# Encoder layer on eight cores: x and weights laid out in long rows, and another order of work at the front

**Trace summary.** The page is one execution under the profiler, slowest core; times in us unless marked ns, Lnnn a source line. Parts: engine busy times, 40 slices in busy tenths (PEclk is TensorE's granted clock), DMA queues, the critical chain, the costliest instruction groups (busy, mean ns, idle before and its releaser), DMA issues.

```text
span 1298.5 us, 29074 instructions; the slowest of 8 cores (1286.5 to 1298.5 us)
## 1 busy us (share of the span) xinstructions
PE 1210.3 (93%) x9744; PEld 586.2 (45%) x9744; DVE 840.6 (65%) x1646; ACT 693.5 (53%) x1029; POOL 290.5 (22%) x411
## 2 busy tenths in 40 slices
PE   1799899999999999999999999999999999999745
PEld 0344354444444454444444454444444454444322
DVE  4415385867768585867768585867768585866463
ACT  2334565646556465646556565656557565645431
POOL 5001122212222122212222122212213122212230
PEclk9999899999999999999999999999999999999878
DMA  8993233344342433344352433344343433324112
GB/s 186 179 149 93 54 101 115 86 147 118 131 135 99 127 105 114 86 147 118 130 135 99 129 104 114 86 147 119 130 135 99 130 102 115 86 82 118 66 66 97
DMA packets 87328, 148.62 MB, mean 114 GB/s; under 512 B 7440, under 2 KB 53776, under 8 KB 87184
## 3 DMA queue, kind: packets, MB, share of 16 engines
q1 hardware_dynamic: 75168, 138.90, 35.7%
q0 software_dynamic: 12016, 7.87, 4.9%
HBM read 85.66 MB, written 33.55 MB: 92 GB/s over the span
## 4 chain that ended last, share of the span: by engine, by line
PE 90%; DVE 3%; DMA 3%; ACT 2%; issue 2%; POOL 0%; SPq 0%; DVEq 0%; POOLq 0%; ACTq 0%
PE ps L361 38%; PE ps L495 17%; PE ps L412 9%; PE ps L462 9%; PE ps L431 5%; PE ps L442 4%; PE ps L369 4%; PE ps L403 2%; DMA sb_XT<-xT 2%; PE ps L451 1%; DVE sb_XN L725 1%; PE ps L474 1%; PE ps L390 1%; DVE sb_XTOK L827 1%; ACT sb_XSQ L547 1%
## 5 line engine op out<-in xcount | busy, mean ns | idle before, releaser
L361 PE MATMUL ps<-sb_XN,sb_Wp 128*128 128x512 bf16 x2248 | 523.5, 383 | 11.6 <-DVE sb_XN L725 11.5
L361 PEld LDWEIGHTS ps<-sb_XN,sb_Wp 128*128 128x128 bf16 x2248 | 211.5, 98 | 260.7 <-issue 27.7
L589 ACT ACTIVATE sb_PT<-ps 128x1024 bf16<-128x1024 f32 x188 | 191.8, 1020 | 87.8 <-PE ps L431 87.5
L892 POOL TENSOR_TENSOR sb_MA<-sb_TO,sb_SGA 128x256 bf16<-128x256 f32 x128 | 103.5, 808 | 406.0 <-DVE sb_TO L777 402.9
L763 DVE TENSOR_TENSOR sb_PT<-sb_PT,sb_ET 128x1024 bf16<-128x1024 bf16 x192 | 130.4, 700 | 39.6 <-ACT sb_PT L589 39.6
L495 PE MATMUL ps<-sb_Wo,sb_MTA 128*128 128x512 bf16 x512 | 135.4, 388 | 16.0 <-POOL sb_MTC L883 9.2
L639 ACT ACTIVATE sb_TH<-sb_XTOK 128x1024 bf16<-128x1024 f32 x64 | 67.5, 1055 | 126.9 <-DVE sb_XTOK L827 126.4
L495 PE MATMUL ps<-sb_Wo,sb_MTC 128*128 128x512 bf16 x512 | 133.3, 383 | 0.0
L758 DVE SCALAR_TENSOR_TENSOR sb_HB<-sb_TH,ps 128x512 bf16<-128x512 f32 x68 | 46.7, 687 | 121.8 <-PE ps L361 100.9
L462 PE MATMUL ps<-sb_R,sb_DG 128*32 128x512 bf16 x2048 | 122.3, 380 | 1.7 <-DVE sb_XTOK L827 1.7
L412 PE MATMUL ps<-sb_Wp,sb_XN 128*128 128x512 bf16 x512 | 118.2, 379 | 0.0
(11 more groups left out here) (88 smaller groups left out, 1398.3 us busy)
## 6 DMA issues: line engine op xcount, KB each, us to landing
sb_R<-sb_HB SPq DMA_DIRECT2D x256, 135.0 KB, 3.2
sb_XTOK<-xtok SPq DMA_DIRECT2D x64, 512.0 KB, 3.6
y<-sb_XTOK SPq DMA_DIRECT2D x64, 512.0 KB, 2.7
sb_XT<-xT SPq DMA_DIRECT2D x15, 2048.0 KB, 9.3
sb_Wp<-w_in POOLq DMA_DIRECT2D x11, 512.0 KB, 32.5
sb_XT<-xT SPq DMA_DIRECT2D x2, 1024.0 KB, 10.5
sb_R<-xT SPq DMA_DIRECT2D x1, 2048.0 KB, 18.1
sb_Wo<-w_out POOLq DMA_DIRECT2D x4, 512.0 KB, 29.2
```

Source lines behind the costliest of these rows:

```text
L361: m = t.matmul(P, lhsT=Wp[:, kc, c0:c0 + 128], rhs=XN[:, kc, x0:x0 + 512], start=(kc == 0), stop=(kc == KC - 1))
L589: a.activation(out=PT[:, i % 2, kb, :, :], in_=PSA[:, b:b + 2, :], func=AF.Exp, scale=0.125, bias=kbias[:, kcol:kcol + 1] if edge else 0.0 ...
L892: g.tensor_tensor(out=MA[:, i % 2, 256 * h:256 * h + 256], in0=TO[:, h, :], in1=SGA[:, i, 256 * h:256 * h + 256], op=ALU.mult).then_inc(s_ ...
```

**Starting point.**

| what | value |
|---|---|
| time before, median of 3 | 1294.54 us (1294.51 to 1519.74) |
| profiled execution | 1300.04 us |
| its span on the slowest core (core 6) | 1298.5 us |
| spans of the eight cores | 1286.5 to 1298.5 us |
| mean granted TensorE clock of core 6 | 0.979 of full speed |
| TensorE matmul busy | 1210.3 us, 93% |
| VectorE, ScalarE, GpSimd busy | 65%, 53%, 22% |
| TensorE busy, 200 to 300 us | 100.00 of 100 us |
| TensorE busy, 0 to 10, 10 to 20, 20 to 30 us | 0.00, 0.52, 3.15 us |
| TensorE busy, 60 to 70 us | 5.15 us, granted clock 0.66 |
| TensorE busy, 80 to 90 us | 7.66 us, granted clock 1.00 |
| TensorE busy, 100 to 150 us | 42.82 of 50 us |

**Computes.**

```python
h = rms_norm(x, norm_g)
proj = h @ w_in                      # 1024 -> 2816
q, k, v, g_attn, u_conv, g_conv = jnp.split(proj, SPLITS, axis=-1)
attn = windowed_gqa(q, k, v, sink)   # 8 heads x 64, 2 kv heads, |t-s| <= 128, ALiBi
conv = conformer_conv(u_conv, ...)   # GLU, depthwise conv (31), LayerNorm, SiLU
mix = jnp.concatenate([attn * jax.nn.silu(g_attn), conv * jax.nn.silu(g_conv)], axis=-1)
y = rms_norm(x + mix @ w_out, final_g)
```

**Modification.** Seven things are changed together.

- x is laid out on the host in 17 units, in each of which a partition's part is one row of 16 KB; before, it was read in 8 pieces of 2 KB (1 KB for the halos).
- Of the halos, x comes in four loads of two chunks of 128 channels each, with a semaphore for each, and ScalarE squares a pair as soon as it is there. They are issued ahead of the four constants that GpSimd's diagonal matrices and VectorE's identity need.
- The weights are stored in slices, each contiguous in a partition both in HBM and in SBUF; the gate's 512 columns are one slice, so there are ten loads and not eleven.
- The scaled halos go to X0, in the place of PT (the probabilities), and not to XN. Scaling unit 1 then waits for no projection of unit 0, and the first exponential waits for the last projection of unit 0.
- TensorE sums the squares of unit 1 ahead of the first projection, spreads unit 1's inverse root after k and v of the halos, and takes the GLU pairs of the halos after that; VectorE scales unit 1 ahead of the halos' `gu`.
- The exponentials of the ALiBi masks (`et`) move from the first list to the third on ScalarE, and from the second to the third on VectorE.
- The loads of the output weights move to the first list of GpSimd.

```diff
 PE_FIRST = (
     "ss0@4 ss1 ss2 ss3",
-    "rb@3 k@0 v@1 gl0@2 gv0@5 gl1@6 gv1@7 ss0@4 ss1 ss2 ss3 gl2@0 gv2@1 gl3@2 gv3@5",
-    "rb@3 k@6 v@7 gl0@0 gv0@1 gl1@2 gv1@5 gl2@6 gv2@7 gl3@0 gv3@1 ss0@4 ss1 ss2 ss3 q0@2 q1@5 q2@6 q3@7 "
+    "rb@3 ss0@4 ss1 ss2 ss3 k@0 v@1 rb+1@6 gl0@2 gv0@5 gl1@7 gv1@0 gl2@1 gv2@2 gl3@5 gv3@3",
+    "k@7 v@0 gl0@1 gv0@2 gl1@5 gv1@3 ss0@4 ss1 gl2@7 gv2@0 ss2 ss3 gl3@1 gv3@2 q0@5 q1@3 q2@6 q3@7 "
     "ga0@0 ga1@1 ga2@2 ga3@5 gc0@0 gc1@1 gc2@2 gc3@3")
 ACT_FIRST = (
-    "sq0 sq1 sq2 sq3 et",
+    "sq0 sq1 sq2 sq3",
     "sq0 sq1 sq2 sq3 ke ve gt0 gt1 gt2 gt3",
-    "ke ve sink gt0 sq0 gt1 sq1 gt2 sq2 gt3 sq3 qe0 qe1 qe2 qe3 gat0 gat1 gat2 gat3 gct0 gct1 gct2 gct3")
+    "sq0 sq1 ke ve et sink gt0 gt1 sq2 sq3 gt2 gt3 qe0 qe1 qe2 qe3 gat0 gat1 gat2 gat3 gct0 gct1 gct2 gct3")
 DVE_FIRST = (
     "rstd",
-    "xn0 xn1 xn2 xn3 xs+1 et gu0 gu1 rstd gu2 gu3",
-    "xn0 xn1 xn2 xn3 gu0 gu1 gu2 gu3 half rstd gad0 gad1 gad2 gad3 gcd0 gcd1 gcd2 gcd3")
+    "xn0 xn1 xn2 xn3 rstd xs+1 xn0+1 xn1+1 xn2+1 xn3+1 gu0 gu1 gu2 gu3",
+    "et gu0 gu1 gu2 half gu3 rstd gad0 gad1 gad2 gad3 gcd0 gcd1 gcd2 gcd3")
 POOL_FIRST = (
-    "w0 w1 w2 w3 w4 w5 w6 w7 w8 w9 w10",
-    "w11 w12 w13 w14",
+    "w0 w1 w2 w3 w4 w5 w6 w7 w8 w9 w10 w11 w12 w13",
+    "",
     "")
 SP_FIRST = (
-    "ldt ldt+1 c",
+    "ldt b ldt+1 c",
     "",
     "ldt R")
...
-    xT_d = din("xT", [2, 128, KC, SEGT])
+    xT_d = din("xT", [17, 128, KC * 512])
...
-    win_d = din("w_in", [11, 128, 256 * KC])
+    win_d = din("w_in", [128, KC * PW])
...
+    slices = [(256 * n, 256) for n in range(7)] + [(1792, 512), (2304, 256), (2560, 256)]
...
+        X0 = PT[:, :, :, :, :].rearrange("p a b c d -> p (a b c d)")[:, 0:KC * 512].rearrange("p (k c) -> p k c", k=KC)
+
         def x_of(u):
             return XR if u == 1 else XT
 
+        def xn_of(u, kc, c0, n):
+
+            return X0[:, kc, c0 - 128:c0 - 128 + n] if u == 0 else XN[:, kc, c0:c0 + n]
+
+        def weight(kc, c0, n):
+            for first, width in slices:
+                if first <= c0 < first + width:
+                    at = KC * first + kc * width + c0 - first
+                    return Wp[:, at:at + n]
...
                 elif kind == "ldt":
                     if x == 0:
-                        h.dma_start(out=XT[:, :, 0:256], in_=xT_d[1, :, :, 0:256]).then_inc(s_xt, 16)
-                        h.dma_start(out=XT[:, :, 256:512], in_=xT_d[0, :, :, 0:256]).then_inc(s_xt, 16)
+                        for p in range(4):
+                            h.dma_start(out=XT[:, 2 * p:2 * p + 2, :].rearrange("p k c -> p (k c)"),
+                                        in_=xT_d[0, :, 1024 * p:1024 * p + 1024]).then_inc(s_x0[p], 16)
...
@@ scalar_program, kind "sq"
                     p = ix[0]
-                    if p == 0:
+                    if x == 0:
+                        a.wait_ge(s_x0[p], 16)
+                    elif p == 0:
                         if x == 1:
                             a.wait_ge(s_xr, 16)
                         else:
-                            a.wait_ge(s_xt, 16 * (x + 1) if x else 32)
+                            a.wait_ge(s_xt, 16 * (x - 1))
@@ scalar_program, kind "ex"
                     if x == 0 and i == 0 and kb == 0:
                         a.wait_ge(s_const["kb"], 16)
+
+                        filled(a, last_proj[0])
+                        a.wait_ge(s_xsh, 2)
@@ vector_program, kind "xn"
                         if x:
                             v.wait_ge(s_xsh, x + 1)
+                        if x >= 2:
                             filled(v, last_proj[x - 1])
                         filled(v, rb)
                     P = PS[use[rb][0]]
                     for kc in range(2 * ix[0], 2 * ix[0] + 2):
-                        o = v.scalar_tensor_tensor(out=XN[:, kc, 128:640], in0=x_of(x)[:, kc, :], scalar=ng[:, kc:kc + 1], in1=P,
+                        o = v.scalar_tensor_tensor(out=xn_of(x, kc, 128, 512), in0=x_of(x)[:, kc, :], scalar=ng[:, kc:kc + 1], in1=P,
                                                    op0=ALU.mult, op1=ALU.mult)
@@ pool_program, kind "w"
                     if x == 0:
-                        g.wait_ge(s_xt, 32)
+                        for p in range(4):
+                            g.wait_ge(s_x0[p], 16)
                     elif x == 5:
                         g.wait_ge(s_xr, 16)
-                    elif x == 11:
-                        g.wait_ge(s_xt, 48)
-                    if x < 11:
-                        g.dma_start(out=Wp[:, :, 256 * x:256 * x + 256],
-                                    in_=win_d[x, :, :].rearrange("p (k c) -> p k c", k=KC)).then_inc(s_w[x], 16)
+                    elif x == 10:
+                        g.wait_ge(s_xt, 16)
+                    if x < 10:
+                        first, width = slices[x]
+                        g.dma_start(out=Wp[:, KC * first:KC * (first + width)],
+                                    in_=win_d[:, KC * first:KC * (first + width)]).then_inc(s_w[x], 16)
...
```

More of the change, by code:

```diff
@@ L166, in build_nc @@
             last_proj[x] = (kind, x, ix)
-    first_use = {("k", 0, ()): (0,), ("q", 1, (0,)): (5,), ("q", 1, (2,)): (6,), ("ga", 1, (0,)): (7, 8),
-                 ("gc", 1, (0,)): (9,), ("gc", 1, (2,)): (10,), ("oa", 0, (0,)): (11, 12, 13, 14)}
+    slices = [(256 * n, 256) for n in range(7)] + [(1792, 512), (2304, 256), (2560, 256)]
+    first_use = {("k", 0, ()): (0,), ("q", 1, (0,)): (5,), ("q", 1, (2,)): (6,), ("ga", 1, (0,)): (7,),
+                 ("gc", 1, (0,)): (8,), ("gc", 1, (2,)): (9,), ("oa", 0, (0,)): (10, 11, 12, 13)}
     first_use.update({("gl", 0, (c,)): (c + 1,) for c in range(4)})
@@ L192, in sem @@
             return st.enter_context(nc.semaphore("s_" + name))
-        Wp = sb("Wp", [128, KC, PW], BF16)
+        Wp = sb("Wp", [128, KC * PW], BF16)
         Wo = sb("Wo", [128, KC, D], BF16)
@@ L256, in build_nc @@
         s_const = {n: sem("c_" + n) for n in ("ng", "dww", "cvec", "kb", "id", "id32", "sink", "fg")}
-        s_w = [sem("w%d" % i) for i in range(15)]
+        s_w, s_x0 = [sem("w%d" % i) for i in range(14)], [sem("x0_%d" % i) for i in range(4)]
         s_memset, s_iota, s_dg = sem("memset"), sem("iota"), sem("dg")
@@ L303, in sync_program @@
         def sync_program(h):
-            for n, dst, src in (("dww", dww, dww_d.rearrange("p a b -> p (a b)")), ("id32", id32, id32_d),
-                                ("id", identf, ident_d), ("ng", ng[:], ng_d)):
-                h.dma_start(out=dst, in_=src).then_inc(s_const[n], 16)
             for kind, x, ix, _ in sp_walk:
-                if kind == "c":
+                if kind == "b":
+                    for n, dst, src in (("dww", dww, dww_d.rearrange("p a b -> p (a b)")), ("id32", id32, id32_d),
+                                        ("id", identf, ident_d), ("ng", ng[:], ng_d)):
+                        h.dma_start(out=dst, in_=src).then_inc(s_const[n], 16)
+                elif kind == "c":
                     for n, dst, src in (("cvec", cvec[:], cvec_d), ("kb", kbias[:], kbias_d),
@@ L314, in sync_program @@
                     if x == 0:
-                        h.dma_start(out=XT[:, :, 0:256], in_=xT_d[1, :, :, 0:256]).then_inc(s_xt, 16)
-                        h.dma_start(out=XT[:, :, 256:512], in_=xT_d[0, :, :, 0:256]).then_inc(s_xt, 16)
+                        for p in range(4):
+                            h.dma_start(out=XT[:, 2 * p:2 * p + 2, :].rearrange("p k c -> p (k c)"),
+                                        in_=xT_d[0, :, 1024 * p:1024 * p + 1024]).then_inc(s_x0[p], 16)
                     else:
-                        seg, j = divmod(x - 1, per_seg)
                         if x >= 2:
                             released(h, ("rb", 0 if x == 2 else x - 1, ()))
-                        h.dma_start(out=x_of(x)[:, :, :], in_=xT_d[seg, :, :, 512 * j + 256:512 * j + 768]).then_inc(s_xr if x == 1 else s_xt, 16)
+                        h.dma_start(out=x_of(x)[:, :, :].rearrange("p k c -> p (k c)"),
+                                    in_=xT_d[x, :, :]).then_inc(s_xr if x == 1 else s_xt, 16)
                 elif kind == "R":
@@ L360, in chunk @@
                 for kc in range(KC):
-                    m = t.matmul(P, lhsT=Wp[:, kc, c0:c0 + 128], rhs=XN[:, kc, x0:x0 + 512],
+                    m = t.matmul(P, lhsT=weight(kc, c0, 128), rhs=xn_of(stage[1], kc, x0, 512),
                                  start=(kc == 0), stop=(kc == KC - 1))
@@ L402, in tensor_program @@
                         for kc in range(KC):
-                            m = t.matmul(P[:, i * 128:(i + 1) * 128], lhsT=XN[:, kc, 128 * i + 128:128 * i + 256],
-                                         rhs=Wp[:, kc, 128:256], start=(kc == 0), stop=(kc == KC - 1))
+                            m = t.matmul(P[:, i * 128:(i + 1) * 128], lhsT=xn_of(x, kc, 128 * i + 128, 128),
+                                         rhs=weight(kc, 128, 128), start=(kc == 0), stop=(kc == KC - 1))
```

(35 more changed lines are left out.)

**Predicted.** TensorE was taken as the bound, busy almost without a gap from about 110 us, with gains only in the front. Start 3, scaling 7 and squares 3 us sum to 13 us, less 1 us for supply: 1282.5 us, range 1274 to 1291.

**Effect.** The kernel now needs 1.2% less time.

| what | before | after |
|---|---|---|
| time, us | 1294.5 | 1278.07 to 1279.30 |
| ratio after to before | | 0.9878, 95% interval 0.985 to 0.9907 |
| profiled execution, us | 1300.04 | 1278.96 |
| spans of the eight cores, us | 1286.5 to 1298.5 | 1273.2 to 1277.4 |
| first projection, median of the cores (lowest to highest), us | 32.30 (31.58 to 33.62) | 32.22 (31.51 to 32.78) |

The change took off 1.2%, or 15.8 us (1294.54 x 0.0122; the interval is 12.0 to 19.4 us); 12.0 us were forecast, and the time lies in the forecast range. Both kernels have executions above 1370 us in which the cores of one die run at a lower granted clock; the comparison leaves them out.

A forecast was written before the change was run, and what follows sets the result against it.

The forecast's parts named there:

- the earlier start: Front, before TensorE's first projection: x issued first in long rows lands near 12 us, not 16.4 us; 3 us gained.
- what the front saves reaches the end: From about 110 us TensorE is busy almost without a gap; each microsecond the first scores start earlier should reach the end.
- Scaling unit 1 beside the halos' projections: TensorE's stand from 59.1 to 64.85 us and slow matmuls after it: scaling runs beside the GLU projections; 7 us gained.
- The squares' pauses: Squares of the next x hold TensorE 2.2 us near 48 us, 2.7 us near 86 us; new order takes most: 3 us.
- this very chain: Before the rsqrt: constants land behind x, GpSimd's product falls into VectorE's way, first weight load near 20 us, not 17.0 us.
- Supply: Weight slices in the front, until about 85 us: projections ask up to 12 us sooner, waits may return; 1 us off.

**Why the prediction was right on the main cause and wrong on the earlier start.**

The main cause of the 15.8 us is the order of the front on TensorE, ScalarE and VectorE. With those orders put back, and the long rows, the early x and the place for the scaled halos kept, the kernel took 1292.1 us against 1279 us with the change and 1294.3 us before. Between the first projection and the first scores TensorE needed a median 59.4 us where it had needed 74.9 us, and these 15.5 us are the gain. More than half of them, 8.1 us on core 6, are the pause for unit 1's scaling and the slow stretch behind it. From there on the two kernels run alike: the next 33.0 us to the third group of convolution matmuls are the same on every core after and on six of eight before (the other two waited 3.6 and 6.4 us longer, for x of a later unit). That part of the forecast, that what the front saves reaches the end, held. How closely 15.5 and 15.8 us agree is chance: the traced execution of the kernel before was one of its slower ones (1300.04 us), and over the executions that can be compared the median core's span fell by 13.5 us (from 1288.5 to 1275.0 us).

Point by point:

- **Scaling unit 1 beside the halos' projections, taken as 7 us.** Right, and a little small: it measured 8.1 us on core 6. The pause of 5.7 us is gone, and so is what followed it: the next projection at a granted clock of 0.50 (3.57 us for eight matmuls, now 1.89 us) and a slower v projection (2.67 us, now 1.95 us). Putting only this scaling back behind the halos' `gu` stages, with nothing else changed, brought a pause of 6.3 us and the half clock back, first scores 8.6 us later, and 1286.9 us. It is the largest single part. The other new orders together are worth 5.2 us, the distance from there to the kernel with all old orders.
- **The squares' pauses, taken as 3 us.** Mis-sized, at about half. The forecast itself had read 4.9 us of pauses and counted on most of them, yet entered 3 us. On core 6 of the kernel before, TensorE spent 3.0 us from 46.71 to 49.74 us on sums that waited for squares, and 3.3 us from 84.63 to 87.9 us. After the change unit 1's sums fall into a stretch in which TensorE waits anyway for the halos' scaling, and unit 2's take 0.34 us twice: 5.6 us, and nearly the same on every core. On core 6 the first pause also had a price behind it that the sum left out: the 32 matmuls after it took 8.49 us, against 7.07 us for as many elsewhere, at a mean granted clock of 0.83. That makes 7 us. It holds for cores 0, 4, 6 and 7; on the other four the clock stayed at 1.00 behind the same pauses. That the pause lowered the clock is read from the order in time alone.
- **The earlier start, taken as 3 us.** This is the step that failed: x landing sooner was to start the first projection 3 us sooner, with the constants behind it taking only a part of that gain. The first projection came at 32.22 us, before at 32.30 us: 0.1 us. x did land sooner: ScalarE had squared half of it by 10 us, where before it began at 16.4 us. But the constants now landed behind x, at 13.4 us. VectorE's cast of the identity, its selector and its masks came after them, most of them 1.7 to 1.95 us each beside GpSimd's 7.56 us product; the rsqrt started at 21.1 us and the weight loads at 20.7 us. The forecast had named this very chain and set it at less than it cost: the constants' wait ate all of the gain. With the constants issued ahead of x and nothing else changed, the rsqrt started at 15.4 us, the first projection at 27.6 us, and the kernel took 1274.9 us.
- **Supply, taken as 1 us against.** It went the other way. In the kernel before, five of eight cores waited for a weight slice near 50 us, 0.3 to 2.2 us each; in the kernel after none does between 30 and 95 us, and a slice of 512 KB lands in a median 22.6 us (core 0) and not 32.5 us (core 6). It was near, though. With the layouts undone and the orders kept, six of eight cores waited 0.6 to 2.7 us and the time was 1284.7 us; with the start 4.7 us earlier, all eight waited, and only 2.9 us of the 4.7 us reached the first scores. The layouts are worth about 1.4 us (0 to 2.7 us) under the old orders and about 6 us under the new. The gains of layout and order don't add up separately; the order makes the supply matter.

So the sum came out 3.8 us short, and these terms, read on core 6, explain 3 us of it: 1 us too little for the scaling, 4 us too little for the squares and the clock behind them, 1 us too much for supply, against 3 us too much for the start. That the total lay so near is in part luck: a gain of 3 us that never came was covered by gains that had been set too small.

What stays open: of the 6 us that the layouts are worth under the new orders, 2.9 us are there at the first scores of the median core; the rest is shared by a wider spread of the cores (the last one's first scores came 4.6 us later, the median core's 2.9 us) and by x of a later unit coming late on some cores (ScalarE waited 3.0 us for it on the worst core), in shares that weren't measured. The new place of the scaled halos wasn't tried alone: it's what lets the scaling start early, and with the old orders it brought nothing that can be told from the layouts' 1.4 us. Nor were the new order of the squares and the later place of the masks' exponentials, so the squares' 5.6 to 7 us are read from traces; the run that stands nearest gives 5.2 us for all the orders other than the scaling's.

**What to carry to other kernels.**

A front that is bound by one engine is read as a list of that engine's pauses, and each pause is priced with the stretch behind it, since the clock there may be half. Giving an early stage's output a place of its own brought nothing here until the orders of the engines used it; a transfer moved to the front of a queue pushes others back, so look up who waits for those, however small they are. Long rows pay where consumers ask faster than the short ones deliver, so test a layout together with the order that will need it.

**What the runs showed of the hardware that wasn't expected.**

- Small VectorE instructions took up to nine times longer beside GpSimd's product. The same mask of 128x128 took 1.95 us while the product ran and 0.21 us right behind its end (the kernel with the constants first, core 7: product until 10.98 us, mask at 10.98 us). The casts were mixed: that of the identity took 1.69 us beside the product, that of the index tile 0.21 us. One of the product's four instructions takes 1.91 us, and each slow VectorE instruction ended with one of them: at 15.21, 17.02, 19.00 and 20.87 us in the kernel after (core 0), where the quarters of the product end at 15.1, 17.0, 18.9 and 20.8 us. The cast of 0.21 us began just as one had ended. The Trainium skill, page "SBUF — State Buffer", section "SBUF: two separate sides", says that VectorE and GpSimd share a pair of ports as an exclusive lock: against a VectorE instruction that uses two ports, or one with two inputs in SBUF, whichever starts first keeps the pair for its whole length. This case agrees in the lengths and the ends; whether these VectorE instructions use two ports, no run here shows.
- Short pauses seem to cost clock too, at times. On core 6 of the kernel before, behind two waits of 1.20 and 0.65 us for squares, with only short sums between them, the granted clock of the next 8.5 us was 0.83. The same pattern near 86 us cost none (1.00), and neither did the first on cores 1, 2, 3 and 5. What decides it isn't shown.
- The granted clock in the records misses the first slow stretch: it reads 1.00 where the eight matmuls of the first projection take 3.57 us (33.57 us before on core 6, 32.42 us after on core 0), as long as eight take at 0.50.
- Constants of 4 to 64 KB took 8.8 to 9.9 us to land behind the 2 MB of x in the same queue, and 1.7 to 3.4 us ahead of it.
